# Moving the exchanged rows of a rotary embedding by transfers inside SBUF instead of by matrix products

## The chip, the core and the metric

The kernel runs on one core of a Trainium2 chip. The core has a matrix engine (TensorE, PE), a vector engine (VectorE, DVE), a scalar engine (ScalarE, ACT), a general engine (GpSimd, POOL) and a sequencer that issues transfers (SyncE, SP). Each engine works through its own list in order and waits on semaphores. The metric is the device time of one execution in microseconds (us), as the median of several runs; lower is better.

## What is computed

Two transformer blocks in float32 for 512 tokens of width 1024. The change concerns the first block's attention, whose queries and keys are normalised and then rotated by their position. Cut to what matters:

```
def partial_rope(x, pos):
    half = ROT_DIM // 2                      # 8 of 64 features of a head
    ang = pos[:, :, None, None] * inv        # inv: 8 frequencies
    x1, x2 = x[..., :half], x[..., half:ROT_DIM]
    rot = concat([x1 * cos(ang) - x2 * sin(ang), x2 * cos(ang) + x1 * sin(ang)])
    return concat([rot, x[..., ROT_DIM:]])

q  = partial_rope(rms_norm(q, q_norm_g), positions)
ks = partial_rope(rms_norm(k_sel, k_norm_g[1]), positions)
kw = partial_rope(rms_norm(k_win, k_norm_g[2]), positions)
```

Beside it the block has a pooling mixer (running means over 2, 4, 8 and 16 tokens), a compressed key and value path, three attention branches, gates, and a feed-forward part.

## The kernel before, in words

Activations are held transposed: features on the 128 partitions, the 512 tokens along the row. A weight matrix is read in chunks of 128 output features. SP loads a chunk into one of two halves of `w_raw`, ACT rounds it to `w_hi` (line 803), POOL or DVE forms the rest `w_lo` (line 570 on POOL, four pieces to a chunk), and PE forms three products for each of eight row tiles, high by high, low by high and high by low (lines 1724 to 1726). DVE then takes the result out of its PSUM bank. No planner runs: the order on each engine is the order in which the code is written, and the semaphores tie the engines together.

The stage around the change is called `fill1`. It holds 16 chunks for gates that are needed much later. Their products are not computed in one go, but spread, by the table `FILL1`, into the gaps of the small work that leads up to attention: `fill(step, n)` on PE runs the next few pieces, `serve(step, n)` on ACT, POOL and DVE does the part of the same chunks that is theirs. On DVE that is the copy of a finished chunk into `stage`, which SP stores to DRAM (line 597). In this stage SP's own list alternates a load (line 593) and a store.

The small work of the stage runs over six tiles n = 0 to 5 of 128 partitions, four of queries and two of keys. A tile holds two heads, one in each half of the partitions. For a tile ACT squares it, PE sums the squares (line 1942), ACT takes the inverse root (lines 892 and 895), and DVE scales the tile (line 1424, counted by `n_gain`); this document calls that step scale(n). Then `rotate(n)` follows. On PE it was a float32 product with the constant matrix `rot` (line 1907), which puts rows 8 to 15 of a head, negated, where rows 0 to 7 stand, and the other way round, and zero elsewhere. On DVE it is tile by cosine (line 1410, `nr_c`), product by sine (line 1412, `nr_s`, counted by `n_sin`), and their sum (line 1415, `n_sum`). rotate(n) stands on DVE behind scale(n+1). After the last tile, ACT computes a sigmoid and a SiLU, PE transposes the values (line 1823) and goes on with pieces of chunks.

POOL has pooling groups 0 and 1 in the same stage, each behind a chunk's `w_lo`, and behind chunk 5's it sets `pc_t` to zero (line 752). DVE has pooling groups 2 and 3 behind the six rotations: a copy (line 528), running sums (line 530) and three smaller steps each. Then comes the compressed key (line 1442, `kc_t`), and `yp_lo` (line 1458), which frees a PSUM bank for the pooling products of PE (line 1991).

Of the kernel before, what the change touches and what calls it, by code (L numbers as in the profile page):

```python
# [36 lines left out]
DH = 64  # L37
# [70 lines left out]
def constants():  # L108

    c = np.zeros((P, N_CONST), np.float32)  # L110
    p = np.arange(P)[:, None]
    m = np.arange(P)[None, :]

    def put(name, value):
        at, n = CONST[name]
        c[:, at:at + n] = value

    put("ident", p == m)
    put("ones", 1.0)
    put("halves", p // DH == m // DH)  # L120

    rot = np.zeros((P, P), np.float32)
    for half in (0, DH):
        for d in range(8):
            rot[half + d + 8, half + d] = -1.0
            rot[half + d, half + d + 8] = 1.0
    put("rot", rot)

    put("causal", np.where(np.arange(T)[None, :] - (T - P) <= p, 0.0, NEG))
    lev = np.zeros((P, 6, P), np.float32)  # L130
    for s in range(6):
        w = 2 ** s
        lev[:, s] = (p // (2 * w) == m // (2 * w)) & (p // w % 2 == 0) & (m // w % 2 == 1)
    put("level", lev.reshape(P, -1))
    put("decay", np.where((p // CH == m // CH) & (m >= p), 0.0, NEG))
    put("strict", m > p)
    pick = np.zeros((P, 2 * GH, P), np.float32)
    for h in range(GH):
        pick[h, h] = 1.0
        pick[32 + h, GH + h] = 1.0  # L140
        pick[DH + h, h] = 1.0
        pick[DH + 32 + h, GH + h] = 1.0
    put("pick", pick.reshape(P, -1))
    tok = (np.arange(NT)[None, :, None] * P + np.arange(P)[:, None, None])
    put("cmp", np.where(np.arange(NCMP)[None, None, :] * 16 + 31 <= tok, 0.0, NEG).reshape(P, -1))
    put("reset", np.arange(T)[None, :] % CH != 0)
    t = np.arange(16)
    put("count", np.stack([1.0 / np.minimum(t + 1, w) for w in (2, 4, 8, 16)]).reshape(1, -1))
    put("cmp_any", p >= 31)
    inv = np.zeros((P, 1), np.float32)  # L150
    freq = np.float32(500000.0) ** (-(np.arange(8, dtype=np.float32) * np.float32(2.0) / np.float32(16)))
    for half in (0, DH):
        inv[half:half + 8, 0] = freq
        inv[half + 8:half + 16, 0] = freq
    put("inv", inv)
    return c
# [48 lines left out]
def two_blocks(nc, t_in, out):  # L205
# [10 lines left out]
    with ctx:  # L216
# [6 lines left out]
        def sem(name):  # L223
            return ctx.enter_context(nc.semaphore(name))
# [208 lines left out]
        n_sq, n_ms, n_ln, n_inv, n_gain = (sem("n_" + x) for x in ("sq", "ms", "ln", "inv", "gain"))  # L433
        n_rot, n_cos, n_sin, n_sum = (sem("n_" + x) for x in ("rot", "cos", "sin", "sum"))
        l_sq, l_ms, l_ln, l_inv, l_out = (sem("l_" + x) for x in ("sq", "ms", "ln", "inv", "out"))
# [150 lines left out]
        def _(sp):  # L586
# [34 lines left out]

            def late(name, b, scratch, stage, between={}):

                n = INFO[name][0]
                for c in range(n):
# [3 lines left out]
                    if c >= 3:  # L629
                        store_late(b, scratch, stage, c - 3)  # L630

            def merge(name, b, last, late_, scratch, stage, first_gate, sg):
# [26 lines left out]
            for name, n, per, kt in STAGES:  # L659
                if name == "fill1":  # L660
                    late(name, 0, late1, stage1)
                elif name == "mix1":
# [58 lines left out]
        def _(pool):  # L721
# [20 lines left out]
            pool.memset(vc_nat[:, :, :], 0.0).then_inc(pad_zero, 1)  # L742
            pool.wait_ge(pad_zero, 3)
            serve = lows("fill1", FILL1, FILLED1)
# [53 lines left out]
        def _(act):  # L798
# [212 lines left out]
            act.wait_ge(c_pe, 4)  # L1011
            act.wait_ge(pad_zero, 3)
            act.activation(vc_nat[0:NCMP, :, :], banks[0:NCMP, BO + 1, 0:2 * DH].rearrange("p (a b) -> p a b", a=2),
# [149 lines left out]
        def _(dve):  # L1163
# [242 lines left out]
            def rotate(n):  # L1406
# [3 lines left out]
                dve.tensor_tensor(nr_c[:, n % 2, :], x, rope[:, 0, :], ALU.mult).then_inc(n_cos, 1)  # L1410
                dve.wait_ge(n_rot, n + 1)
                dve.tensor_tensor(nr_s[:, n % 2, :], bank(BT + n % 2), rope[:, 1, :], ALU.mult).then_inc(n_sin, 1)
                dve.wait_ge(n_cos, n + 1)
# [37 lines left out]

            dve.wait_ge(pad_zero, 3)
            for half in range(2):
# [262 lines left out]
        def _(pe):  # L1716
# [186 lines left out]

            def rotate(n):
                pe.wait_ge(n_gain, n + 1)
                wait(pe, n_sin, n - 1)
                pe.matmul(bank(BT + n % 2), const("rot"), p1[:, tiles[n], :], start=True, stop=True)\
                    .then_inc(n_rot, 1)

            def compress():  # L1910
# [28 lines left out]
            for n in range(6):  # L1939
                pe.wait_ge(n_sq, n + 1)  # L1940
                wait(pe, n_ln, n - 1)
                pe.matmul(bank(BS + n % 2), halves, nr_sq[:, n % 2, :], start=True, stop=True).then_inc(n_ms, 1)
                if n:
                    rotate(n - 1)
                fill("norm", n)
                if n == 0:
                    compress()
                elif n == 2:
                    add_parts()
            rotate(5)  # L1950
            pe.wait_ge(c_act, 2)
# [5 lines left out]
            pe.wait_ge(gates_ready, 1)  # L1957
            pe.wait_ge(n_sin, 5)
            for k in range(NT):
# [6 lines left out]
            pe.wait_ge(n_ln, 6)  # L1966
            pe.wait_ge(n_sin, 6)
            fill("compress", 1)
# [331 lines left out]
```

## Time and profile before

| | us |
|---|---|
| median of three runs | 1560.74 |
| lowest and highest of them | 1560.55, 1562.16 |
| the profiled execution, its own time | 1561.8 |
| its span, first to last instruction | 1560.0 |
| PE busy in the span | 1530.2 |
| DVE busy | 905.6 |
| ACT busy | 576.7 |
| POOL busy | 211.4 |

The profiled execution is one run beside the others, so its own time differs by about 1 us from their median; between span and time lie 1.8 us that no instruction fills. PE is busy nearly throughout, so what the kernel loses is to be looked for where PE stands still, and what an edit saves is worth its time only if it moves the end of that work. The rows were read over the stretch from 92 to 153 us, in which the six rotations and the pooling lie.

### The profile page before, as it was taken

The numbers are of one execution on the slowest core, as the hardware profiler recorded it, in microseconds if no ns is written. First come the engines' busy times: TensorE is split into PE (matmuls) and PEld (weight loads), VectorE is DVE, ScalarE is ACT, GpSimd is POOL, SyncE is SP. The second block draws the span as 40 slices with busy tenths as digits, with TensorE's granted clock in tenths as the row PEclk, the third lists the DMA queues.
The fourth block names the chain that finished last, engine by engine and source line by source line (L and its number), as shares of the span: only waits on it lengthen the run. The fifth ranks groups of instructions, "written<-read, shape, count | busy, mean of one in ns | idle before, by whom it ended". The sixth has DMA issues, their size and how long they took to land.

```text
span 1560.0 us, 21485 instructions
## 1 busy us (share of the span) xinstructions
PE 1530.2 (98%) x7704; PEld 1233.1 (79%) x7704; DVE 905.6 (58%) x1446; ACT 576.7 (37%) x885; POOL 211.4 (14%) x263
## 2 busy tenths in 40 slices
PE   9999999999999999999999999999999999999997
PEld 7876676788888888888788888777888888888885
DVE  6138666465666666333775753346566888887333
ACT  5234466444333333222326523236444233222221
POOL 2557212100000000000002462141100000000000
PEclk9999999999999999999999999999999999999998
DMA  6623112242322323222222351252432233223221
GB/s 209 224 75 101 62 42 89 109 146 86 106 94 94 105 85 126 93 93 78 94 95 102 112 149 41 96 209 82 147 123 95 94 96 101 99 94 120 93 93 72
DMA packets 58244, 164.72 MB, mean 106 GB/s; under 512 B 11952, under 2 KB 12344, under 8 KB 58048
## 3 DMA queue, kind: packets, MB, share of 16 engines
q1 hardware_dynamic: 52928, 158.07, 30.5%
q10 hardware_dynamic: 5248, 5.74, 1.2%
q8 instruction: 43, 0.70, 0.2%
q14 instruction: 25, 0.20, 0.0%
HBM read 148.83 MB, written 14.96 MB: 105 GB/s over the span
## 4 chain that ended last, share of the span: by engine, by line
PE 91%; DVE 3%; ACT 2%; DMA 2%; issue 1%; SPq 0%; POOL 0%; DVEq 0%; ACTq 0%
PE banks L1724 27%; PE banks L1725 26%; PE banks L1726 26%; PE banks L1823 2%; PE banks L1834 2%; PE banks L1865 2%; DMA X<-in_x 1%; ACT w_hi L803 1%; PE banks L2144 0%; PE banks L2108 0%; PE banks L2135 0%; PE banks L2124 0%; PE banks L2097 0%; PE banks L2064 0%; DMA w_raw<-in_w_mix 0%
## 5 line engine op out<-in xcount | busy, mean ns | idle before, releaser
L1724 PE MATMUL banks<-h_hi,w_hi 128*128 128x512 f32 x1312 | 525.9, 401 | 6.0 <-DVE stage L1188 2.0
L1726 PE MATMUL banks<-h_hi,w_lo 128*128 128x512 f32 x1312 | 512.1, 390 | 0.0
L1725 PE MATMUL banks<-h_lo,w_hi 128*128 128x512 f32 x1312 | 512.0, 390 | 0.0
L803 ACT ACTIVATE w_hi<-w_raw 128x1024 fp32r<-128x1024 f32 (+1 forms) x226 | 249.3, 1103 | 464.0 <-PE banks L1726 409.0
L1724 PEld LDWEIGHTS banks<-h_hi,w_hi 128*128 128x128 f32 x1312 | 246.6, 188 | 85.7 <-issue 23.6
L1726 PEld LDWEIGHTS banks<-h_hi,w_lo 128*128 128x128 f32 x1312 | 246.7, 188 | 52.3
L1725 PEld LDWEIGHTS banks<-h_lo,w_hi 128*128 128x128 f32 x1312 | 246.9, 188 | 51.0 <-issue 2.9
L562 DVE TENSOR_TENSOR w_lo<-w_raw,w_hi 128x1024 fp32r<-128x1024 f32 (+1 forms) x168 | 217.9, 1297 | 82.2 <-ACT w_hi L803 82.0
L570 POOL TENSOR_TENSOR w_lo<-w_raw,w_hi 128x256 fp32r<-128x256 f32 x232 | 182.4, 818 | 350.4 <-ACT w_hi L803 350.3
L1724 PE MATMUL banks<-act_hi,w_hi 128*128 128x512 f32 x352 | 136.9, 389 | 0.0
L1725 PE MATMUL banks<-act_lo,w_hi 128*128 128x512 f32 x352 | 136.9, 389 | 0.0
L1726 PE MATMUL banks<-act_hi,w_lo 128*128 128x512 f32 x352 | 136.9, 389 | 0.0
L1188 DVE TENSOR_TENSOR t_raw<-banks,rms_inv 128x512 f32<-128x512 f32 x66 | 45.6, 691 | 78.2 <-PE banks L1726 71.4
L1211 DVE TENSOR_TENSOR X<-X,banks 128x512 f32<-128x512 f32 (+1 forms) x32 | 22.0, 688 | 98.6 <-PE banks L1726 98.6
L875 ACT ACTIVATE act_hi<-t_gate 128x512 f32 (+1 forms) x44 | 27.8, 632 | 133.7 <-DVE t_gate L1280 133.7
L1724 PEld LDWEIGHTS banks<-act_hi,w_hi 128*128 128x128 f32 x352 | 66.1, 188 | 13.8
L1726 PEld LDWEIGHTS banks<-act_hi,w_lo 128*128 128x128 f32 x352 | 66.1, 188 | 13.8
L1725 PEld LDWEIGHTS banks<-act_lo,w_hi 128*128 128x128 f32 x352 | 66.1, 188 | 13.5
L912 ACT ACTIVATE at_p<-at_sm,cols 128x128 f32<-128x128 f32 (+2 forms) x96 | 52.9, 552 | 57.0 <-PE banks L1823 41.4
L758 POOL MEMSET x_inv<- 128x2048 f32 x1 | 1.8, 1812 | 518.5 <-DVE p2a L1188 518.5
L872 ACT ACTIVATE t_gate<-t_gate 128x512 f32<-128x512 f32 x44 | 27.9, 633 | 94.0 <-DVE t_gate L1256 94.0
L1724 PE MATMUL banks<-mix_hi,w_hi 128*128 128x512 f32 x128 | 49.8, 389 | 0.0
(299 smaller groups left out, 1742.0 us busy)
## 6 DMA issues: line engine op xcount, KB each, us to landing
w_raw<-in_w_up SPq DMA_DIRECT2D x88, 512.0 KB, 3.4
w_raw<-in_w_fill SPq DMA_DIRECT2D x44, 512.0 KB, 3.5
w_raw<-in_w_down SPq DMA_DIRECT2D x32, 704.0 KB, 4.0
late_scratch<-stage SPq DMA_DIRECT2D x44, 256.0 KB, 2.0
w_raw<-in_w_mix SPq DMA_DIRECT2D x16, 512.0 KB, 4.3
sg<-late_scratch SPq DMA_DIRECT2D x16, 512.0 KB, 3.8
w_raw<-in_w_out SPq DMA_DIRECT2D x16, 512.0 KB, 3.5
w_raw<-in_w_in SPq DMA_DIRECT2D x13, 512.0 KB, 3.5
```

Of the source, the lines that this page charges most:

```text
L562: eng.tensor_tensor(w_lo[:, c.slot, 0:kt * P], w_raw[:, c.slot, 0:kt * P], w_hi[:, c.slot, 0:kt * P], ALU.subtract).then_inc(lo_ready, PIECES)
L570: eng.tensor_tensor(w_lo[:, c.slot, cols], w_raw[:, c.slot, cols], w_hi[:, c.slot, cols], ALU.subtract).then_inc(lo_ready, 1)
L803: act.activation(w_hi[:, c.slot, 0:kt * P], w_raw[:, c.slot, 0:kt * P], ACT.Copy)\
L872: act.activation(t_gate[:, j, :], t_gate[:, j, :], ACT.Silu).then_inc(silu_done[b], 1)
L912: act.activation(a.p[:, s % 2, half, off:off + w], a.sm[:, half, off:off + w], ACT.Exp, bias=a.nbias[:, c:c + 1], scale=DH ** -0.5, accum_ ...
L1188: return dve.tensor_tensor(dst, src, rms_inv[:, :], ALU.mult)
L1724: pe.matmul(dst, w_h, hi[:, kr, :], start=first and n == 0, stop=False)
L1725: pe.matmul(dst, w_h, lo[:, kr, :], start=False, stop=False)
L1726: mm = pe.matmul(dst, w_l, hi[:, kr, :], start=False, stop=last and n == len(ks) - 1)
L1823: return pe.transpose(dst, src, ident[0:n, 0:n])
L1834: mm = pe.matmul(banks[:, BS + half, off:off + w], q_tile(j)[rows(half), i * P:(i + 1) * P], k_tile(j, b)[rows(half), 0:w], start=True, st ...
L1865: mm = pe.matmul(banks[rows(half), BO + j % 2, i * P:(i + 1) * P], v_tile(j, b, half, k), a.pt[u % 2][half][:, off + k * P:off + (k + 1) * P],
```

## The change

The six products with `rot` on PE go. In their place SP issues four transfers for each tile, inside SBUF, of 8 rows of 2 KB each: rows 8 to 15 of each head into rows 0 to 7 of `nr_s`, and the other way round (`partners`). They are counted by `rot_in`, one for each of the two halves of `nr_s`. All other rows of `nr_s` are set to zero once by POOL, and DVE multiplies `nr_s` by the sine table in place. The sign moves into the table: the frequencies of the first 8 rows are negated, which changes their sine and not their cosine. The matrix `rot` is still used for the compressed key, now without its minus.

```
-            rot[half + d + 8, half + d] = -1.0
+            rot[half + d + 8, half + d] = 1.0
-        inv[half:half + 8, 0] = freq
+        inv[half:half + 8, 0] = -freq
+            rope_tiles = (4, 5, 6, 7, KS, KW)
+            def partners(n):
+                sp.wait_ge(n_gain, n + 1)
+                sp.wait_ge(pad_zero, 4)
+                wait(sp, n_sum, n - 1)
+                for side in range(2):
+                    for first in (0, DH):
+                        to, of = first + 8 * side, first + 8 * (1 - side)
+                        sp.dma_start(nr_s[to:to + 8, n % 2, :], p1[of:of + 8, rope_tiles[n], :])                            .then_inc(rot_in[n % 2], 16)
...
+                    late(name, 0, late1, stage1, {3: several(0, 1), 4: several(3)}, {3: several(2), 4: several(4, 5)})
...
+            pool.wait_ge(rel_stored, 16)
+            pool.memset(nr_s[:, :, :], 0.0).then_inc(pad_zero, 1)
...
-                dve.wait_ge(n_rot, n + 1)
-                dve.tensor_tensor(nr_s[:, n % 2, :], bank(BT + n % 2), rope[:, 1, :], ALU.mult).then_inc(n_sin, 1)
+                dve.wait_ge(rot_in[n % 2], 64 * (n // 2 + 1))
+                dve.tensor_tensor(nr_s[:, n % 2, :], nr_s[:, n % 2, :], rope[:, 1, :], ALU.mult).then_inc(n_sin, 1)
...
-            def rotate(n):
-                pe.wait_ge(n_gain, n + 1)
-                wait(pe, n_sin, n - 1)
-                pe.matmul(bank(BT + n % 2), const("rot"), p1[:, tiles[n], :], start=True, stop=True)\
-                    .then_inc(n_rot, 1)
...
-                if n:
-                    rotate(n - 1)
...
-            rotate(5)
...
-            pe.wait_ge(n_sin, 5)
...
-            pe.wait_ge(n_sin, 6)
```

On PE, around the sums of squares of tiles 4 and 5 before (`nr_sq` holds the squares, `p_66` the tiles, `h_hi` and `w_hi` the operands of a chunk's products):

```order
L1942 MATMUL banks<-nr_sq,consts 128x512 [waits n_ln,n_sq]
L1907 MATMUL banks<-p_66,consts 128x512 [waits n_sin,n_gain]
L1724 MATMUL banks<-h_hi,w_hi 128x512 [waits lo_ready]
L1725 MATMUL banks<-h_lo,w_hi 128x512
L1726 MATMUL banks<-h_hi,w_lo 128x512
...
L1724 MATMUL banks<-h_hi,w_hi 128x512 [waits filled1,lo_ready]
```

And the same place in the changed kernel:

```order
L1959 MATMUL banks<-nr_sq,consts 128x512 [waits n_ln,n_sq]
L1747 MATMUL banks<-h_hi,w_hi 128x512 [waits lo_ready]
L1748 MATMUL banks<-h_lo,w_hi 128x512
L1749 MATMUL banks<-h_hi,w_lo 128x512
...
L1747 MATMUL banks<-h_hi,w_hi 128x512 [waits filled1,lo_ready]
```

Only the row of line 1907 is gone, with its wait for DVE; the pieces of the chunk stand as before.

On SP, from the first chunks of `fill1` on, the list before (`late_scratch` is the DRAM side of the stores):

```order
L593 DMA w_raw<-in_w_fill 128x1024 x4
L597 DMA late_scratch<-stage_101 128x512
L593 DMA w_raw<-in_w_fill 128x1024
L597 DMA late_scratch<-stage_101 128x512
L593 DMA w_raw<-in_w_fill 128x1024
```

And in the changed kernel, where line 633 is the transfer of 8 rows:

```order
L594 DMA w_raw<-in_w_fill 128x1024 x4
L633 DMA nr_s<-p_66 8x512 x8
L598 DMA late_scratch<-stage_101 128x512
L633 DMA nr_s<-p_66 8x512 x4
L594 DMA w_raw<-in_w_fill 128x1024
L633 DMA nr_s<-p_66 8x512 x4
L598 DMA late_scratch<-stage_101 128x512
L633 DMA nr_s<-p_66 8x512 x8
L594 DMA w_raw<-in_w_fill 128x1024
```

The 24 transfers stand between four loads and stores that were neighbours; the last load shown is that of chunk 5, which now stands behind the transfers of tile 5.

## Rows read from the trace of the kernel before

**Rows 1.** The page: shares of the span in the chain that ended last.
```profile
PE 91%; DVE 3%; ACT 2%; DMA 2%; issue 1%; SPq 0%; POOL 0%; DVEq 0%; ACTq 0%
```

**Rows 2.** Chain that ended last, 85 to 180 us: start, duration, what.
```profile
121.41 0.86 PE banks L1907 x2
...
140.40 0.69 DVE stage L1188
```

**Rows 3.** Timeline of PE: start, duration, what, idle before it and its releaser.
```profile
123.49 0.40 PE L1724 MATMUL banks<-h_hi,w_hi 128*128 128x512 f32 x1
...
131.72 0.66 PE L1823 MATMUL banks<-consts,p 128*128 128x128 f32 x4 [1.34 <-ACT hid_t L996]
...
152.67 1.96 PE L1991 MATMUL banks<-p,pool_w 128*128 128x512 f32 x4 [2.40 <-DVE yp_lo L1458]
```

**Rows 4.** Timeline of ACT: rounding of chunk 5.
```profile
133.86 1.06 ACT L803 ACTIVATE w_hi<-w_raw 128x1024 fp32r<-128x1024 f32 x1 [0.85 <-PE banks L1726]
```

**Rows 5.** Timeline of DVE: scale(2) to scale(5), the second stage copy, the last sum.
```profile
112.87 1.11 DVE L1424 SCALAR_TENSOR_TENSOR p<-p,params,nr_r 128x512 f32<-128x512 f32 x1 [0.67 <-ACT nr_r L895]
...
118.25 0.75 DVE L1424 SCALAR_TENSOR_TENSOR p<-p,params,nr_r 128x512 f32<-128x512 f32 x1 [1.42 <-ACT nr_r L895]
...
121.36 0.68 DVE L1188 TENSOR_TENSOR stage<-banks,rms_inv 128x512 f32<-128x512 f32 x1
122.74 1.09 DVE L1424 SCALAR_TENSOR_TENSOR p<-p,params,nr_r 128x512 f32<-128x512 f32 x1 [0.70 <-ACT nr_r L895]
...
127.22 0.75 DVE L1424 SCALAR_TENSOR_TENSOR p<-p,params,nr_r 128x512 f32<-128x512 f32 x1 [0.50 <-ACT nr_r L895]
...
132.47 1.13 DVE L1415 TENSOR_TENSOR p<-nr_c,nr_s 128x512 f32<-128x512 f32 x1
```

**Rows 6.** Groups of DVE, 92 to 153 us: count, busy us, mean ns, idle before.
```profile
L1415 DVE TENSOR_TENSOR p<-nr_c,nr_s 128x512 f32<-128x512 f32 x6 | 6.1, 1020 | 0.6
L1410 DVE TENSOR_TENSOR nr_c<-p,rope 128x512 f32<-128x512 f32 x6 | 5.8, 962 | 0.0
...
L1412 DVE TENSOR_TENSOR nr_s<-banks,rope 128x512 f32<-128x512 f32 x6 | 4.1, 680 | 0.0
```

**Rows 7.** Timeline of POOL: chunks 2, 3, 5, the zeroing, a chunk later.
```profile
109.46 3.42 POOL L570 TENSOR_TENSOR w_lo<-w_raw,w_hi 128x256 fp32r<-128x256 f32 x4 [11.16 <-ACT w_hi L803]
...
119.31 3.42 POOL L570 TENSOR_TENSOR w_lo<-w_raw,w_hi 128x256 fp32r<-128x256 f32 x4 [0.89 <-ACT w_hi L803]
...
135.00 4.31 POOL L570 TENSOR_TENSOR w_lo<-w_raw,w_hi 128x256 fp32r<-128x256 f32 x4 [0.79 <-ACT w_hi L803]
139.25 3.52 POOL L752 MEMSET pc_t<- 128x4096 f32 x1
...
164.83 2.83 POOL L570 TENSOR_TENSOR w_lo<-w_raw,w_hi 128x256 fp32r<-128x256 f32 x4 [13.35 <-ACT w_hi L803]
```

**Rows 8.** Timeline of DVE: the copies that open pooling groups 2 and 3.
```profile
134.41 0.42 DVE L528 COPY pool_pad<-p 128x512 f32<-128x512 f32 x1
...
141.01 2.04 DVE L528 COPY pool_pad<-p 128x512 f32<-128x512 f32 x1
```

**Rows 9.** Transfers: three groups with KB and us to landing, two stretches of SP.
```profile
w_raw<-in_w_fill SPq DMA_DIRECT2D x44, 512.0 KB, 3.5
...
a<-a_scratch SPq DMA_DIRECT2D x8, 16.0 KB, 2.0
x_inv<-inv_scratch SPq DMA_DIRECT2D x8, 16.0 KB, 3.7
...
122.75 0.33 SPq L593 DMA_DIRECT2D w_raw<-in_w_fill  x1
...
919.16 3.88 SPq L542 DMA_DIRECT2D x_inv<-inv_scratch  x8
```

**Rows 10.** Busy time by stretch: PE, PEld, DVE, ACT, POOL, granted clock, DMA.
```profile
9.00:10.00 1.00, 1.00 (x4) 0.81 (x3) 0.38 (x1) 0.66 (x1) 0.00 (x0) 0.50 0.80 174
130.00:132.00 2.00, 0.66 (x4) 0.28 (x4) 2.00 (x4) 1.64 (x3) 1.92 (x3) 1.00 0.00 0
```

More of the change, by code:

```diff
@@ L433, in two_blocks @@
         n_sq, n_ms, n_ln, n_inv, n_gain = (sem("n_" + x) for x in ("sq", "ms", "ln", "inv", "gain"))
-        n_rot, n_cos, n_sin, n_sum = (sem("n_" + x) for x in ("rot", "cos", "sin", "sum"))
+        n_cos, n_sin, n_sum = (sem("n_" + x) for x in ("cos", "sin", "sum"))
+        rot_in = [sem(f"rot_in{s}") for s in range(2)]
         l_sq, l_ms, l_ln, l_inv, l_out = (sem("l_" + x) for x in ("sq", "ms", "ln", "inv", "out"))
@@ L620, in place_inverses, with late @@
                 place(sp, x_inv, 0)
-            def late(name, b, scratch, stage, between={}):
+            rope_tiles = (4, 5, 6, 7, KS, KW)
[7 more added lines that the diff above has]
+                        sp.dma_start(nr_s[to:to + 8, n % 2, :], p1[of:of + 8, rope_tiles[n], :])                            .then_inc(rot_in[n % 2], 16)
+            def late(name, b, scratch, stage, between={}, behind={}):
                 n = INFO[name][0]
@@ L630, in late @@
                         store_late(b, scratch, stage, c - 3)
+                    if c in behind:
+                        behind[c]()
             def merge(name, b, last, late_, scratch, stage, first_gate, sg):
@@ L660, in _, with several, issue @@
                 if name == "fill1":
-                    late(name, 0, late1, stage1)
+                    def several(*tiles):
+                        def issue():
+                            for n in tiles:
+                                partners(n)
+                        return issue
+                    late(name, 0, late1, stage1, {3: several(0, 1), 4: several(3)}, {3: several(2), 4: several(4, 5)})
                 elif name == "mix1":
@@ L742, in _ @@
             pool.memset(vc_nat[:, :, :], 0.0).then_inc(pad_zero, 1)
-            pool.wait_ge(pad_zero, 3)
+            pool.wait_ge(rel_stored, 16)
+            pool.memset(nr_s[:, :, :], 0.0).then_inc(pad_zero, 1)
+            pool.wait_ge(pad_zero, 4)
             serve = lows("fill1", FILL1, FILLED1)
@@ L1011, in _ @@
             act.wait_ge(c_pe, 4)
-            act.wait_ge(pad_zero, 3)
+            act.wait_ge(pad_zero, 4)
             act.activation(vc_nat[0:NCMP, :, :], banks[0:NCMP, BO + 1, 0:2 * DH].rearrange("p (a b) -> p a b", a=2),
@@ L1450, in _ @@
             dve.wait_ge(c_dve, 3)
-            dve.wait_ge(pad_zero, 3)
+            dve.wait_ge(pad_zero, 4)
             for half in range(2):
```

## The prediction

> **What bounds the kernel now.** I read the page first: PE holds 91% of the chain that ended last [rows 1]. So the products that the change removes do lie on the path in name, and the question is whether their time reaches the end. For that I followed the chain through the stretch of the rotations, then the timelines of PE, ACT, DVE, POOL and SP there. Three things are to be seen.
>
> First, up to tile 4 the chain runs on PE through four of the six rotation products at 0.86 us each (the last of the four is shown, [rows 2]). The other two stand behind the last sum of squares. From there ACT carries the chain to the transposes, before which PE idles 1.34 us for ACT's `hid_t` [rows 3]. So two of six products lie in time that PE has to wait through anyway.
>
> Second, the chain leaves PE again at 140.40, where DVE copies a stage out [rows 2], and returns to it only at 152.67, where PE has waited 2.40 us for DVE's `yp_lo` [rows 3]. So whatever PE gains before 140 us must also be gained by DVE's pooling of group 3, or PE only waits longer at 152.67.
>
> Third, that pooling opens with a copy that took 2.04 us, where the same copy for group 2 took 0.42 [rows 8]. It began at 141.01 and ended at 143.05, just after POOL's zeroing of `pc_t` ended at 139.25 + 3.52 = 142.77 [rows 7]. I read this as DVE held by POOL for some 1.6 us. So the point that decides is the end of that zeroing: to move the end of the kernel, POOL must get there earlier.
>
> **The change, part by part.** The time of the end is the time before, plus what the zeroing's end moves, plus what DVE comes late for it.
>
> PE loses six products. Four on the path give 4 x 0.86 = 3.4 us at the last sum of squares, and the ACT chain behind it starts that much earlier. A little comes back: PE's first piece of chunk 3 stood at 123.49 and needs the stage copy that ended at 121.36 + 0.68 = 122.04 [rows 3, 5]; 1.45 us of room against 3.4 us of advance, while DVE itself moves forward, so I leave PE some 2 to 3 us ahead at the transposes. The other two products only lengthen PE's idle time there from 1.34 to 1.34 + 2 x 0.86 = 3.1 us.
>
> POOL is what counts. From chunk 2 to the zeroing it stands idle twice for ACT's `w_hi`, 0.89 us before chunk 3 and 0.79 before chunk 5 [rows 7]. ACT's part of these chunks waits for PE (chunk 5's for the end of chunk 3, [rows 4]), so with PE 2 us earlier both gaps can close: at most 0.89 + 0.79 = 1.68 us, although PE gains twice as much. The rest of POOL's time is its own work.
>
> Against that stands a cost that the trace shows in other instructions. DVE's product by the sine reads a PSUM bank and a table now, and takes 680 ns each time. After the change both inputs are in SBUF, like those of the product by the cosine and of the sum, of the same size, which take 962 and 1020 ns in the mean in this stretch [rows 6]. I take their mean, 991: 0.31 us more on each of six, 1.9 us on DVE. POOL pays as well: four pieces of `w_lo` take 2.83 us where DVE is hardly in the way, and 3.42 to 4.31 in this stretch [rows 7]. With two such DVE instructions in the four pieces of chunk 2 that is 0.59 / 2 = 0.3 us for each; I take 0.35. Of the six products by the sine, three (tiles 0, 2 and 5) fall beside POOL's `w_lo`, the others beside its pooling, where DVE is the one that waits. That is 3 x 0.35 = 1.05 us for POOL. It may be nothing, if POOL is always first, or 6 x 0.35 = 2.1.
>
> Here a rule bears on it. The Trainium skill, SBUF — State Buffer, section "Who interferes with whom", says that a DVE instruction with two SBUF inputs and a GpSimd instruction that reads SBUF exclude each other for a whole instruction. That speaks against the change, and the rows of line 1412 beside 1410 and 1415 agree with it. By the rule each product could wait a whole piece of `w_lo`, 2.83 / 4 = 0.71 us, which makes 4.2 us on DVE instead of 1.9.
>
> Net for the zeroing: 1.68 - 1.05 = 0.6 us earlier.
>
> Does DVE arrive in time? The rotations end at 132.47 + 1.13 = 133.60. In them DVE idles 0.67, 1.42, 0.70 and 0.50 us for ACT's inverse roots [rows 5], together 3.29, and an earlier PE takes those away. With the 1.9 us above, the rotations end 3.29 - 1.9 = 1.4 us earlier, and DVE comes to its copy at 141.01 - 1.4 = 139.6, while the zeroing ends at 142.77 - 0.6 = 142.1. So DVE has 2.5 us to spare, and that covers what the transfers may cost.
>
> The transfers. Eight small ones took SP 3.88 us to issue, 0.49 each [rows 9], so four start within 1.46 us. No transfer inside SBUF is in the trace. Those of the same 16 KB land in 2.0 us at best and 3.7 at worst [rows 9], both from DRAM; I take 2.0, since these have only 8 rows of 2 KB. That is 3.5 us from scale(n) to rows that have landed. Between them DVE has the rest of rotate(n-1), scale(n+1) and the product by the cosine to do, 0.96 + 0.99 + 1.02 + 0.92 (the mean of the four rows of line 1424, [rows 5]) + 0.96 = 4.8, less some 0.3 in which neighbours overlap: 4.5 us. So no wait at 2.0. At 3.7 DVE waits 0.7 us; a wait holds back the next scaling too, so it comes on every other tile, three times, 2.1 us, still inside the 2.5. The Trainium skill, DMA: Bandwidth & Descriptors, section "Anatomy of one DMA", puts a fixed 2 us on a transfer, mostly for the receipt of the write, which is heaviest for HBM; by that the waits are none, and the row of 2.0 us agrees with it where that of 3.7 does not.
>
> Queues that are passed: SP's load of chunk 5 stood at 122.75 [rows 9] and now waits for scale(5), which was at 127.22 + 0.75 and comes some 2 us earlier with the rest, then for the four issues of tile 5, so it starts near 128, and with the 3.5 us of such loads [rows 9] lands near 131.5. ACT needs it at 133.86 less the 2 us that PE is ahead, so it is just in time; a microsecond more would hold POOL's chunk 5 and with it the zeroing. The store of stage 0 and the load of chunk 4 move by 1 or 2 us into room of several. POOL's zeroing of `nr_s` lies in the 11.16 us in which POOL waits before chunk 2 [rows 7]; a quarter of the row of `pc_t`, 0.9 us, costs nothing.
>
> **Sum.** 0.6 us off the profiled execution's own 1561.8 gives 1561.2. That execution lay 1.06 us above the median of the runs, 1560.74, so against the median the forecast is 1560.1. After 152.67 everything hangs on PE and on loads that semaphores release, and moves with it. A difference under 0.2%, 3.1 us, is about what a measurement of this kernel can't tell from none.
>
> **Rivals.**
> - *The zeroing's full gain.* POOL pays nothing for the new SBUF reads: 1.68 us, 1559.1. For it speaks that POOL's pooling steps show no stretch beside DVE; against it the 3.42 and 4.31 of rows 7.
> - *PE's whole gain.* If DVE's copy comes before the zeroing starts (139.25 less 0.6 to 1.7), it isn't held, and up to PE's 3.4 us arrive: 1557.3. That asks DVE to be 3.3 us early, all its idle time and no cost of the SBUF inputs. Rows 6 speak against it.
> - *The transfers take the place of the products, and the kernel is slower.* DVE waits at the product by the sine. It decides from where three waits exceed the 2.5 us: 3 x (L - 3.0) > 2.5, a landing of L = 3.8. At L = 5.0 it is 3 x 2.0 - 2.5 - 0.6 = 2.9 us more, 1563.6. The slowest 16 KB row, 3.7, is at its edge; that these four share one queue with loads of 512 KB speaks for it, that DRAM takes no part against.
> - *Nothing arrives.* POOL pays 2.1 us and no gap is left: 0.4 us more, 1561.2. The same follows if PE's clock drops in the longer idle time: at the opening it was granted 0.50, which is 1.2 GHz, after PE had waited for its inputs, while at 130 to 132, with a third of the time busy, it was 1.00 [rows 10]. The lost time would lie where PE waits anyway.
>
> **How the numbers follow.** The forecast (within 0.8 us of 1560.1) has 0.42, the zeroing's full gain 0.15, nothing arrives 0.20, PE's whole gain 0.09, the slower one 0.14. The range leaves out the greater part of PE's whole gain and of the slow tail, 1558.0 to 1563.0. Faster by over 0.2% takes PE's whole gain, 0.09; slower by over 0.2% needs L above 5 and gets 0.10 of the 0.14; the rest, 0.81, is within 0.2%.
>
> **What the profile after would show.** Right: four products fewer on PE's chain and the idle time before the transposes near 3 us; line 1435's product by the sine near 1 us instead of 0.68; POOL's two gaps gone and its zeroing 0 to 1.7 us earlier; DVE's copy for group 3 still long and ending with the zeroing; PE still waiting for `yp_lo`. Wrong: a product by the sine that starts late behind a transfer, a landing of 4 us or more, chunk 5's `w_hi` waiting for its load, or a copy for group 3 of 0.42 us, which would mean that DVE was there before POOL.

## The result, and the profile after

The changed kernel takes 1564.87 us in the median of 12 runs (1562.33 to 1568.13). The kernel before, run beside it 12 times, takes 1562.63 (1560.55 to 1566.21). The ratio is 1.0015 with an interval of 1.0008 to 1.0022: a little slower, and above the range of 1558.0 to 1563.0. The profiled execution took 1564.24 us over a span of 1562.4, against 1561.8 and 1560.0 before. About 1.9 us of the distance from the forecast is its base: the three runs that it started from had a median of 1560.74, the twelve have 1562.63 (1562.63 - 1560.74 = 1.89). Set against the twelve, 2.24 us more would lie just inside the range, whose top stood 2.26 above its base; the direction would be wrong all the same. The rest, 0.6 us forecast as gained and 2.2 us measured as lost, is to be explained.

The chain that ended last has the same shape [rows 1]; only a per cent went from DMA to DVE; the 2.4 us have to be looked for in one stretch.

```profile
PE 91%; DVE 4%; ACT 2%; DMA 1%; issue 1%; POOL 0%; SPq 0%; DVEq 0%; ACTq 0%
```

To compare times across the two traces they are counted from the last copy out of PSUM ahead of the rotations. It stands at 92.66 us in the kernel before and at 92.22 in the one after, in the timelines of DVE:

```profile
92.66 0.69 DVE L1188 TENSOR_TENSOR p<-banks,rms_inv 128x512 f32<-128x512 f32 x1 [4.75 <-PE banks L1726]
```

```profile
92.22 0.69 DVE L1211 TENSOR_TENSOR p<-banks,rms_inv 128x512 f32<-128x512 f32 x1 [4.75 <-PE banks L1749]
```

So a row of after is "later" by its difference in time plus 0.44 us. First two groups of DVE over 92 to 135 us after the change, the products by the sine and the scalings, in the columns of [rows 6]:

```profile
L1435 DVE TENSOR_TENSOR nr_s<-nr_s,rope 128x512 f32<-128x512 f32 x6 | 7.1, 1182 | 0.3 <-DMA nr_s<-p 0.3
L1447 DVE SCALAR_TENSOR_TENSOR p<-p,params,nr_r 128x512 f32<-128x512 f32 x6 | 6.4, 1064 | 10.1 <-ACT nr_r L918 10.1
```

The product by the sine went from 680 to 1182 ns in the mean, 3.0 us over the six. The transfers themselves hardly hold DVE: 0.3 us in all. Next the chain of waits after the change, where it leaves PE at the first and third rotation:

```profile
109.34 1.15 DVE nr_s L1435
...
112.38 0.47 PE banks L1747
...
118.46 1.71 DVE nr_s L1435
```

The four products of 0.86 us are gone from the chain [rows 2], and DVE's longer ones stand in it instead: PE now waits for stage copies that come behind them. Now POOL. Two of its pooling steps before, the copy and the last sum of group 1, and then its timeline after:

```profile
122.67 0.61 POOL L528 COPY pool_pad<-p 128x512 f32<-128x512 f32 x1
...
128.74 1.28 POOL L536 TENSOR_TENSOR p<-pool_pad,p 128x512 f32<-128x512 f32 x1
```

```profile
109.05 3.86 POOL L571 TENSOR_TENSOR w_lo<-w_raw,w_hi 128x256 fp32r<-128x256 f32 x4 [10.29 <-ACT w_hi L826]
...
119.69 4.04 POOL L571 TENSOR_TENSOR w_lo<-w_raw,w_hi 128x256 fp32r<-128x256 f32 x4
123.67 1.07 POOL L529 COPY pool_pad<-p 128x512 f32<-128x512 f32 x1
...
129.95 1.77 POOL L537 TENSOR_TENSOR p<-pool_pad,p 128x512 f32<-128x512 f32 x1
...
136.57 3.89 POOL L571 TENSOR_TENSOR w_lo<-w_raw,w_hi 128x256 fp32r<-128x256 f32 x4 [0.51 <-ACT w_hi L826]
140.41 3.52 POOL L775 MEMSET pc_t<- 128x4096 f32 x1
...
149.48 3.34 POOL L571 TENSOR_TENSOR w_lo<-w_raw,w_hi 128x256 fp32r<-128x256 f32 x4 [1.25 <-ACT w_hi L826]
```

Its idle time before chunk 3 is gone and that before chunk 5 is 0.51 us instead of 0.79 [rows 7], together 1.17 us gained. But the zeroing of `pc_t` starts at 140.41, which is 1.60 us later counted as above (48.19 against 46.59). So POOL's own work grew by 1.60 + 1.17 = 2.8 us. The `w_lo` of chunks 2 to 5 took 16.06 us instead of 15.26, 0.8 more; nearly all of the rest, 1.9, is in the pooling steps: a copy of 0.61 takes 1.07, a last sum of 1.28 takes 1.77. The copy that opens DVE's group 3 still ends just behind the zeroing [rows 8], in DVE's timeline after, where a stage copy that waits for PE stands ahead of it:

```profile
132.59 0.81 DVE L1435 TENSOR_TENSOR nr_s<-nr_s,rope 128x512 f32<-128x512 f32 x1 [0.33 <-DMA nr_s<-p]
133.50 1.03 DVE L1438 TENSOR_TENSOR p<-nr_c,nr_s 128x512 f32<-128x512 f32 x1
...
141.67 0.69 DVE L1211 TENSOR_TENSOR stage<-banks,rms_inv 128x512 f32<-128x512 f32 x1 [0.45 <-PE banks L1749]
142.28 1.93 DVE L529 COPY pool_pad<-p 128x512 f32<-128x512 f32 x1
```

That stage copy starts 1.71 us later than before (49.45 after the mark, against 47.74 [rows 2]), for a reason on PE that is shown below. So two delays of about one size meet at the copy for group 3: it starts 1.71 us later, and the zeroing that holds it ends 1.60 us later.

SP and ACT show the queue that the transfers lengthen; chunk 5's load [rows 9] starts at 131.29, and ACT waits 3.31 us for it:

```profile
123.16 8.08 SPq L633 DMA_DIRECT2D nr_s<-p  x8
131.29 0.49 SPq L594 DMA_DIRECT2D w_raw<-in_w_fill  x1
```

```profile
135.44 1.06 ACT L826 ACTIVATE w_hi<-w_raw 128x1024 fp32r<-128x1024 f32 x1 [3.31 <-DMA w_raw<-in_w_fill]
```

Last PE, with the rows that answer to [rows 3]: the idle time ahead of the transposes, the next transposes, the pooling products of groups 2 and 3, and the score products behind them:

```profile
130.37 1.11 PE L1846 MATMUL banks<-consts,p 128*128 128x128 f32 x4 [3.09 <-ACT hid_t L1019]
...
136.29 0.60 PE L1846 MATMUL banks<-consts,p 128*128 128x128 f32 x4
...
153.79 3.35 PE L2003 MATMUL banks<-p,pool_w 128*128 128x512 f32 x4 [2.52 <-DVE yp_lo L1481]
...
158.37 3.68 PE L2013 MATMUL banks<-kc_two,p 128*128 128x62 f32 x32
```

The pooling products start 1.56 us later than before (61.57 against 60.01) and take 3.35 us instead of 1.96, so the score products behind them come 2.97 us later: 66.15 against 63.18. The rows of the next transposes and of the score products before are

```profile
134.98 0.60 PE L1823 MATMUL banks<-consts,p 128*128 128x128 f32 x4
...
155.84 3.68 PE L2001 MATMUL banks<-kc_two,p 128*128 128x62 f32 x32
```

Why they take longer is in the busy time by stretch after (PE, PEld, DVE, ACT, POOL, granted clock, DMA): the clock fell to 0.50, which is 1.2 GHz, both behind the idle time at the transposes and behind that at the pooling products. Before, it was 1.00 at 130 to 132 [rows 10], and also from 132 to 136 and from 152 to 156.

```profile
130.00:136.00 6.00, 5.63 (x16) 4.57 (x17) 5.53 (x8) 1.47 (x4) 5.92 (x5) 0.50 0.47 141
152.00:154.00 2.00, 0.21 (x1) 0.24 (x2) 1.94 (x4) 0.00 (x0) 0.82 (x2) 0.80 0.47 154
154.00:156.00 2.00, 2.00 (x3) 0.94 (x4) 0.31 (x1) 0.12 (x1) 0.00 (x0) 0.50 0.65 240
```

The first of the two drops is not hidden in a wait: PE is busy for 5.63 of its 6 us. The first transposes start 0.91 us earlier than before (38.15 after the mark, against 39.06), the next ones 1.75 us later (44.07 against 42.32). The chain of waits that ended last runs through PE's products at half clock, and from there through the stage copy to DVE's copy for group 3.

### The profile page after: what moved, and what is told of

Its sections match the earlier page's. It is cut to its first block, busy times and chain, and to the rows that moved or that the text cites. A ratio compares the mean times of both kernels' runs of the same rounds, so it can differ in the third digit from the quotient of the medians.

```text
span 1562.4 us, 21486 instructions
## 1 busy us (share of the span) xinstructions
PE 1529.3 (98%) x7692; PEld 1232.4 (79%) x7692; DVE 910.3 (58%) x1446; ACT 577.3 (37%) x885; POOL 215.1 (14%) x264
## 4 chain that ended last, share of the span: by engine, by line
PE 91%; DVE 4%; ACT 2%; DMA 1%; issue 1%; POOL 0%; SPq 0%; DVEq 0%; ACTq 0%
PE banks L1747 27%; PE banks L1749 26%; PE banks L1748 26%; PE banks L1846 2%; PE banks L1857 2%; PE banks L1888 2%; PE banks L2156 0%; DMA w_raw<-in_w_in 0%; ACT w_hi L826 0%; PE banks L2120 0%; PE banks L2147 0%; PE banks L2136 0%; PE banks L2109 0%; PE banks L2076 0%; DMA w_raw<-in_w_mix 0%
```

## The experiments

The theory that came out of these rows: DVE and POOL get in each other's way more often once the product by the sine reads SBUF, POOL comes late with the zeroing, and the zeroing holds DVE. Its rivals: the late load, the clock, and the slower products themselves. Where an expectation names a stretch, it is the time from the mark above to the score products in the profiled execution, 63.18 us before and 66.15 after. All ratios are to the kernel before, run on the same chip in the same series; the intervals are 95%.

**One part of the change at a time.** Only the product by the sine reads SBUF, where POOL has set `nr_s` to zero, and the products on PE stay:

```diff
-  dve.tensor_tensor(nr_s[:, n % 2, :], bank(BT + n % 2), rope[:, 1, :], ALU.mult)
+  dve.tensor_tensor(nr_s[:, n % 2, :], nr_s[:, n % 2, :], rope[:, 1, :], ALU.mult)
```

> The kernel before, with all its rotation products, but the product by the sine reads the zeroed nr_s instead of the PSUM bank (so the exchanged rows are left out of the result). Theory: VectorE and GpSimd hold each other up as after the change, the product by the sine takes 1.0 to 1.2 us instead of 0.68, the zeroing of pc_t ends 1.0 to 1.6 us later than before, and the stretch of 63.18 us becomes 64.2 to 64.9. Rivals, that the transfers or the missing products cost it: 63.2 us.

Measured: 1567.4 us, 1.0028 (1.0018 to 1.0038). In the median this part alone costs more than the whole change, though the two intervals overlap. The stretch is 69.15 us, beyond the expected 64.2 to 64.9: the pooling products start 3.20 us later than before, and behind them another 2.77 us are lost at a granted clock of 0.50 (154 to 160). The zeroing is 0.76 us later, not 1.0 to 1.6. DVE and POOL of this kernel show how:

```profile
139.62 3.16 DVE L534 TENSOR_SCALAR pool_pad<-pool_pad 128x496 f32<-128x496 f32 x1
```

```profile
130.12 8.92 POOL L570 TENSOR_TENSOR w_lo<-w_raw,w_hi 128x256 fp32r<-128x256 f32 x8
138.98 3.52 POOL L754 MEMSET pc_t<- 128x4096 f32 x1
```

POOL runs chunks 4 and 5 without a pause and then zeroes from 138.98 to 142.50. DVE's scaling of group 2, which took 0.84 us before, begins at 139.62 and ends at 142.78: the zeroing now catches a step of group 2, and delays with it all that follows in groups 2 and 3.

Only the products of tiles 2 to 5 go, without transfers:

```diff
-  pe.matmul(bank(BT + n % 2), const("rot"), p1[:, tiles[n], :], ...).then_inc(n_rot, 1)
+  if n < 2:
+      pe.matmul(bank(BT + n % 2), const("rot"), p1[:, tiles[n], :], ...).then_inc(n_rot, 1)
```

> The kernel before with the rotation products of tiles 2 to 5 left out (tiles 0 and 1 are still formed, and the later tiles read their results again, so the rotation of four tiles is not computed). Measure: the stretch from the last copy of the first projection on VectorE to the first score product on TensorE, 63.18 us before (92.66 to 155.84) and 66.15 after the change (92.22 to 158.37). Theory, that the loss is the SBUF inputs of the product by the sine, a late load and a clock drop: without the products alone GpSimd closes its two gaps, and the stretch is 61.5 to 62.5 us, or about 1.4 more if the clock drops at the pooling products of groups 2 and 3. Rival, that the missing products themselves cost it all through the clock of TensorE: 64.5 us or more.

Measured: 1563.87 us, 1.0007 (0.9997 to 1.0018): no gain from work that leaves PE is seen. The stretch is 66.94 us, not the 61.5 to 62.5, or 1.4 more, of the theory. The zeroing does start earlier (137.23), and for just that reason it meets the scaling of group 2. DVE, POOL and PE:

```profile
136.72 4.29 DVE L534 TENSOR_SCALAR pool_pad<-pool_pad 128x496 f32<-128x496 f32 x1
```

```profile
137.23 3.52 POOL L752 MEMSET pc_t<- 128x4096 f32 x1
```

```profile
150.68 0.41 PE L1989 MATMUL banks<-kc_t,consts 128*128 128x31 f32 x2 [3.46 <-DVE kc_t L1442]
152.95 3.75 PE L1993 MATMUL banks<-p,pool_w 128*128 128x512 f32 x4 [1.86 <-DVE yp_lo L1458]
```

What PE saved it spends waiting, 3.46 and 1.86 us, and then runs at half clock (granted 0.50 from 152 to 158). Of the 3.76 us that the stretch is longer than before, 1.17 are the later start of the pooling products and 2.59 are lost behind it, so the rival, the clock, has a part in it.

The 24 transfers alone, with DVE waiting for them, on top of the products:

```diff
+  sp.dma_start(nr_s[to:to + 8, n % 2, :], p1[of:of + 8, rope_tiles[n], :]).then_inc(rot_in[n % 2], 16)
...
+  dve.wait_ge(rot_in[n % 2], 64 * (n // 2 + 1))
```

> The kernel before, with its products and a product by the sine that reads PSUM, plus the 24 transfers at the places where the change puts them, on which VectorE waits as it does after the change (nothing reads what they bring). Theory: they cost only what the late load of chunk 5 costs, 0 to 1 us, stretch 63.2 to 64.2. Rival, that the transfers and SyncE's longer list are the main cost: 65 us or more.

Measured: 1565.15 us, 1.0013 (1.0003 to 1.0022). The stretch is 65.76 us, above the 63.2 to 64.2 of the theory and in the rival's "65 us or more": the pooling products start 0.89 us later, and 1.69 us more are lost behind that, at a clock that fell again (0.50 from 154 to 156). Its product by the sine, which still reads PSUM, takes 0.68 us. The late load is plain in ACT's timeline and in POOL's; that it alone makes the delay is not shown:

```profile
135.17 1.06 ACT L825 ACTIVATE w_hi<-w_raw 128x1024 fp32r<-128x1024 f32 x1 [2.36 <-DMA w_raw<-in_w_fill]
```

```profile
136.31 3.48 POOL L572 TENSOR_TENSOR w_lo<-w_raw,w_hi 128x256 fp32r<-128x256 f32 x4 [2.76 <-ACT w_hi L825]
```

The three parts sum to 0.48%, the change to 0.15%. They don't add up. The rows suggest why, each moves the zeroing against DVE's steps and PE's waits against the clock; no run shows the sum term by term.

**Taking the zeroing away from DVE.** It is put ahead of POOL's chunk 2, in the 10 us in which POOL is idle:

```diff
+  pool.wait_ge(c_pe, 1)
+  pool.memset(pc_t[:, :, :], 0.0).then_inc(blk_zero, 1)
   serve = lows("fill1", FILL1, FILLED1)
   ...
-  pool.wait_ge(c_pe, 1)
-  pool.memset(pc_t[:, :, :], 0.0).then_inc(blk_zero, 1)
```

In the kernel before:

> The kernel before with GpSimd's zeroing of pc_t moved ahead of chunk 2, into the time in which it waits. Theory, that VectorE's copy for pooling group 3 is held until that zeroing ends: the copy takes 0.4 to 0.9 us instead of 2.04 and the stretch of 63.18 us becomes 61.6, which is 1.6 us or 0.1% of the whole. Rival, that the copy is slow for another reason: 2.04 us again and 63.2.

Measured: 1561.41 us, 0.9989 (0.9979 to 0.9998). Both copies take 0.42 us, as expected, but the stretch is 64.52 us and not 61.6. `kc_t` is written 2.07 us earlier (54.83 after the mark, against 56.90), yet PE, busy with its chunks, comes to the products that read it at 57.14, where it came at 57.20 before. So the pooling products start only 0.37 us earlier, and here they run at half clock:

```profile
151.89 3.65 PE L1991 MATMUL banks<-p,pool_w 128*128 128x512 f32 x4 [2.20 <-DVE yp_lo L1458]
```

In the kernel after:

> The kernel after, with the zeroing of pc_t put ahead of POOL's chunk 2, into the 10 us in which POOL stands idle. Theory (DVE's copy for group 3 is held by the zeroing, and so everything that makes POOL late reaches PE): that copy takes 0.42 us instead of 1.93, yp_lo comes at least 1.5 us earlier, and the time goes from 1.0015 of the kernel before to 1.0005 or less. Rival (POOL isn't what holds the end; the rotations' slower products on DVE are): DVE's copy is short but yp_lo comes less than 0.7 us earlier, and the time stays within 0.0004 of 1.0015.

Measured: 1562.69 us, 0.9997 (0.9989 to 1.0006), clear of the 1.0015 of the kernel after. The copy for group 3 takes 0.81 us, and the pooling products start 1.5 us earlier, here without a drop of the clock:

```profile
152.37 1.95 PE L2003 MATMUL banks<-p,pool_w 128*128 128x512 f32 x4 [2.20 <-DVE yp_lo L1481]
```

In this execution the half clock behind the transposes was also over sooner (1.00 from 134 on, where the kernel after has 0.50 up to 136), and the copy for group 3 starts 0.43 us earlier, as its stage copy need not wait for PE. So of the 1.5 us the zeroing has the greater part, and not all. In the kernel sine_from_sbuf:

> The kernel sine_from_sbuf (the sine product reads SBUF, the products stay; 1.0028 of the kernel before), with the zeroing of pc_t put ahead of POOL's chunk 2. What is left out: the product by the sine multiplies zeros in place of the exchanged rows. Theory (the slower products on DVE and POOL cost little by themselves; the price is that the zeroing then holds DVE's scaling of group 2, L534, for 3.16 us): that scaling takes 0.84 us, the score products come at least 3 us earlier than in sine_from_sbuf, and the time is 1.0000 to 1.0008 of the kernel before. Rival (the slower products themselves reach the end): the time stays at 1.002 or more.

Measured: 1562.71 us, 0.9999 (0.9990 to 1.0008), where it was 1.0028 with the zeroing in its old place. Its products by the sine are as slow as they were (1.21 to 1.75 us each), but the steps of groups 2 and 3 are short:

```profile
139.56 0.42 DVE L534 TENSOR_SCALAR pool_pad<-pool_pad 128x496 f32<-128x496 f32 x1
...
141.55 0.42 DVE L528 COPY pool_pad<-p 128x512 f32<-128x512 f32 x1
```

The stretch is 62.88 us, 6.3 less than in sine_from_sbuf. So the slower products reach the end for the most part through the zeroing. But the kernel before, too, came out lower with the early zeroing. Set against zero_early, 0.9989, the change is still 0.0008 dearer with the zeroing out of the way, about the width of the intervals, where it was 0.0015 dearer with the zeroing in place. How much of its loss comes through the zeroing alone is therefore not resolved.

**The late load.** The load of chunk 5 is issued ahead of the last eight transfers:

```diff
-  late(..., {3: several(0, 1), 4: several(3)}, {3: several(2), 4: several(4, 5)})
+  late(..., {3: several(0, 1), 4: several(3), 5: several(4, 5)}, {3: several(2)})
```

> The kernel after, with SP's load of chunk 5 issued ahead of the transfers of tiles 4 and 5, not behind them. Theory (the late load holds POOL's zeroing): w_hi of chunk 5 no longer waits 3.31 us for its load, POOL's 0.51 us before chunk 5 is gone, the zeroing of pc_t starts 0.5 us earlier than the 140.41 of the kernel after, and the time goes from 1.0015 of the kernel before to about 1.0012. First rival (an earlier zeroing catches an earlier one of DVE's operations): it starts before DVE's scaling of group 2 (L535, 0.84 us) does, that scaling then takes 3 to 4 us, PE waits over 3 us for kc_t, and the time is 1.002 or more. Second rival (the load doesn't matter): 1.0015 with the zeroing where it was.

Measured: 1565.66 us, 1.0017 (1.0008 to 1.0026). The load is in time and POOL's pause before chunk 5 is gone, and the zeroing starts 0.3 us earlier; the time is none the better. Both rivals are half right: the load brings nothing, and a POOL without pauses takes from DVE, though at another step than expected.

```profile
131.45 8.59 POOL L571 TENSOR_TENSOR w_lo<-w_raw,w_hi 128x256 fp32r<-128x256 f32 x8
139.99 3.52 POOL L775 MEMSET pc_t<- 128x4096 f32 x1
143.48 8.14 POOL L571 TENSOR_TENSOR w_lo<-w_raw,w_hi 128x256 fp32r<-128x256 f32 x8
```

```profile
140.11 0.69 DVE L537 TENSOR_TENSOR p<-pool_pad,p 128x512 f32<-128x512 f32 x1
...
141.44 2.35 DVE L529 COPY pool_pad<-p 128x512 f32<-128x512 f32 x1
...
148.38 0.84 DVE L535 TENSOR_SCALAR pool_pad<-pool_pad 128x496 f32<-128x496 f32 x1
...
149.87 1.16 DVE L537 TENSOR_TENSOR p<-pool_pad,p 128x512 f32<-128x512 f32 x1
```

Chunks 6 and 7 now follow each other without the 1.25 us of pause that the kernel after has there, and three late steps of group 3 run beside them in 0.84, 0.58 and 1.16 us. In the kernel after the first two fall into that pause and the third starts as it ends, and they take 0.42, 0.18 and 0.69:

```profile
148.80 0.42 DVE L535 TENSOR_SCALAR pool_pad<-pool_pad 128x496 f32<-128x496 f32 x1
...
149.47 0.69 DVE L537 TENSOR_TENSOR p<-pool_pad,p 128x512 f32<-128x512 f32 x1
```

**The clock.** Two products whose result is not used fill PE's wait ahead of the pooling products:

```diff
   pe.matmul(banks[:, BT, 0:NCMP], const("rot"), kc_t[:, :], start=True, stop=True).then_inc(c_pe, 1)
+  for _ in range(2):
+      pe.matmul(bank(BO), const("rot"), p1[:, VS, :], start=True, stop=True)
```

> The kernel before, with two more products of the 128x512 f32 kind (0.86 us each) on PE in the 2.40 us in which it waits for yp_lo ahead of the pooling products of groups 2 and 3; their result is not used. Theory (in most executions of the kernel before PE's clock falls to one half at those products, though it didn't in the one profiled): clock 1.00 there, those products 1.96 us, and the time 0.9990 to 0.9995 of the kernel before. Rival (the clock falls there only in the changed kernels): 1.0000, or a little more where the two products reach past the wait.

Measured: 1561.92 us, 0.9995 (0.9987 to 1.0004): not told apart from none. Its runs lie closer together, 1561.04 to 1563.36 in 12, where the 35 of the kernel before beside them reach from 1559.34 to 1566.44.

> The kernel after, with the same two products on PE in its 2.52 us of waiting for yp_lo. Theory (1.4 of the 2.97 us by which the scores come later is the clock at the pooling products): those products take 1.96 us instead of 3.35, the clock stays at 1.00, and the time goes from 1.0015 of the kernel before to about 1.0006. Rival (the time lost to the clock lies where PE waits anyway, as the prediction had it): the clock is 1.00 and the time still 1.0015.

Measured: 1564.53 us, 1.0010 (1.0002 to 1.0019). PE's timeline shows the clock term gone:

```profile
154.11 1.96 PE L2005 MATMUL banks<-p,pool_w 128*128 128x512 f32 x4 [0.18 <-DVE yp_lo L1481]
```

The row gives back 1.39 us; the median moves by 0.0005, 0.8 us, with intervals that overlap. So the clock is a part of the loss in the profiled execution, and how large a part in the median stays open.

The list of runs says more, since it holds the mean granted clock of each run. Of the 12 runs of the kernel after, 11 have 0.995 or less; of the 98 runs of the kernel before in the three series of the experiments, 30. Among runs of one mean clock the two kernels are close: at 0.995, 1564.67 us (6 runs) against 1564.34 (20 runs); at 0.994, 1565.96 (4) against 1565.23 (7). So most of the 2.24 us between the medians goes along with a lower mean clock after the change. That is a connection and not a cause shown: the rows have the clock fall where PE has waited, so both may come from one delay, and no run keeps the clock up everywhere. The 12 runs of the kernel before that were taken beside the change have no clock on record.

Four more products fill PE's wait ahead of the transposes:

```diff
+  if n == 5:
+      pe.matmul(bank(BT), const("rot"), p1[:, VS, :], start=True, stop=True)
...
+  for _ in range(3):
+      pe.matmul(bank(BT), const("rot"), p1[:, VS, :], start=True, stop=True)
```

> The kernel after, with four more products of 0.86 us on PE in the 3.09 us in which it waits ahead of the transposes of the values; their result is not used. Theory (the half clock of 130 to 136 makes PE late, and through it chunk 5 and the zeroing): the clock stays at 1.00, the stage copies come about 0.7 us earlier, and the time goes from 1.0015 of the kernel before to 1.0010 or less. Rival (what is late there is chunk 5's load and POOL, not PE): the clock stays at 1.00 and the time is within 0.0003 of 1.0015.

Measured: 1566.91 us, 1.0022 (1.0012 to 1.0031), which is not told apart from 1.0015 and no gain. The clock stays at 1.00 there, and PE's next transposes start 1.83 us earlier than in the kernel after (42.24 after the mark, against 44.07). But the copy for group 3, which starts 0.36 us earlier, is held until the zeroing ends as it was. ACT and so POOL's chunk 7 are earlier too, and again DVE runs beside a POOL without pause, its last sum taking 1.16 us; PE waits longer for `kc_t`, and at the pooling products the clock falls after all:

```profile
144.47 8.14 POOL L571 TENSOR_TENSOR w_lo<-w_raw,w_hi 128x256 fp32r<-128x256 f32 x8
```

```profile
152.37 0.41 PE L2003 MATMUL banks<-kc_t,consts 128*128 128x31 f32 x2 [2.71 <-DVE kc_t L1465]
154.75 3.75 PE L2007 MATMUL banks<-p,pool_w 128*128 128x512 f32 x4 [1.97 <-DVE yp_lo L1481]
```

So each of the two delays at that copy is enough to hold it: in the kernel after PE is as late as the zeroing, and with PE in time the zeroing is left.

**Together.** The kernel before with the early zeroing and the two products, and the kernel after with both and the earlier load:

> The kernel before, with both helps together: the zeroing of pc_t ahead of POOL's chunk 2 (0.9989 alone) and two more products on PE in its wait ahead of the pooling products (0.9995 alone). Theory (the two are different terms and add up): copies of 0.42 us, products of 1.96 us at a clock of 1.00, and 0.9980 to 0.9988 of the kernel before. Rival (with the zeroing gone PE's own order sets the time of the score products): 0.9989 or more.

> The kernel after, with the load of chunk 5 ahead of the transfers of tiles 4 and 5, the zeroing of pc_t ahead of POOL's chunk 2, and the two more products on PE. Theory (the zeroing was what held the end, and the clock the rest): 0.9985 to 0.9995 of the kernel before, about the same as before_zero_gap or a little slower. Rival (the removed products then reach the end after all): faster than before_zero_gap by 1 us or more.

Measured: 1562.33 us, 0.9999 (0.9990 to 1.0008), and 1563.07 us, 1.0000 (0.9991 to 1.0009). Both lie above what was expected. The two helps don't add up in the medians, and after_all is not told apart from before_zero_gap; the rival that the removed products then reach the end is not borne out. The one version whose interval lies below 1 is zero_early, by its edge, and before_zero_gap, which has the same early zeroing, does not repeat it. A version that is surely better than the kernel before was not found.

## Why the prediction was wrong

- **The step that failed** is "Net for the zeroing: 1.68 - 1.05 = 0.6 us earlier". Measured: 1.60 us later. The term that was mis-sized is what POOL pays, 2.8 us instead of 1.05. On `w_lo` it paid 0.8, about as put; 1.9 more it paid on its pooling steps, which the prediction had put at nothing, since it held that beside the pooling DVE is the one that waits. Both wait. POOL's pauses gave 1.17 instead of 1.68, because chunk 5's load came late.
- **PE's lead** was sized at 2 to 3 us at the transposes and was 0.9 (38.15 after the mark, against 39.06 [rows 3]): without its own products PE waits for the stage copies that stand on DVE behind the longer products by the sine.
- **The clock** is the second step that failed. The prediction put the time lost by a drop at the transposes where PE waits anyway. The drop came, but the lost time lay in products that follow without a wait, and made PE 1.75 us late at the next transposes. And what follows 152.67 was said to move with it: it did not, as the clock at the pooling products added 1.39 us.
- **The sine products** were sized at 991 ns and took 1182, 3.0 us instead of 1.9 for the six, below the 4.2 of the bound. The scalings stretched too, from 868 to 1064 ns. So the rotations ended 1.4 us later (134.53, 42.31 after the mark, against 133.60, 40.94) and not 1.4 us earlier; DVE's idle time for inverse roots shrank from 13.2 to 10.1 us, by 3.1, as forecast.
- **In sum**, 1561.2 for the profiled execution, plus 2.2 for the copy that the zeroing lets go 1.60 us later instead of 0.6 earlier, plus 1.4 for the clock, less 0.44 for the earlier start of the stretch, is 1564.4; it took 1564.24. That the sum closes does not show that the zeroing is the cause of the 2.2, as PE's lateness behind the transposes is about as large at the same copy. That the zeroing matters is shown by after_zero_early and sine_zero_early; how the loss in the medians divides between it and the clock stays open.
- **The deciding point was half right**: the copy for group 3 is held until the zeroing ends, and PE's saving doesn't reach the end. But it is not the only point. In zero_early the hold is gone altogether and the pooling products start only 0.37 us earlier, since PE's own work comes next; so an earlier end of the zeroing arrives in full only if PE stays ahead by as much. Nor was it seen that the same zeroing, come earlier, catches an earlier step: products_out, where it starts 1.13 us earlier, shows that the rival "full gain" would not simply have come. "PE's whole gain" was not tested.
- **The transfers** land as put, in about 2.0 us in the chain of load_ahead: DVE waits once, for 0.33 us. (The slowest transfers of 16 KB in the trace before, `y_inv` on ACT's queue, landed in 3.9 us and not 3.7 as the prediction read; nothing came to hang on it.) Their issue is not as put: four took SP 2.65 us, 0.66 each (its timeline is below), not 0.49; and with tile 5 scaled at 128.18 instead of some 126, the load of chunk 5 was not "just in time". That ACT waits for it was named ahead as a sign of being wrong: it waited 3.31 us, and rounded chunk 5 2.0 us later than before (43.22 after the mark, against 41.20 [rows 4]). It cost POOL 0.51 us, and load_ahead shows that curing it brings nothing.

```profile
113.48 2.65 SPq L633 DMA_DIRECT2D nr_s<-p  x4
```

- Of the rivals, "nothing arrives" comes nearest: it lets POOL pay 2.1 us and gain 1.68, where POOL paid 2.8 and gained 1.17. It too put the clock's loss where PE waits anyway. The slower rival names a loss of 2.9 us, near the measured 2.2, but by chance: its slow transfers did not come.

## What to carry to other kernels

Idle time of POOL beside a busy DVE is not free to be closed: DVE's late steps ran short in such a pause in the kernel after, and long without it in load_ahead and idle_filled. Before pricing an operand that moves from PSUM to SBUF, list what the other of the two engines runs beside it, and let both pay. And look for the one long instruction on POOL (here a zeroing of 3.5 us that could stand 35 us earlier): what it catches depends on a microsecond, so small edits upstream shift the result until it is moved. Where several paths are within a microsecond of each other, as here PE's own work and the zeroing, curing one shows the next, and a forecast has to follow each of them.

## What the runs showed of the hardware

- The zeroing, which only writes, held DVE's copies (2.35 us instead of 0.41) and scalings (4.29 instead of 0.84) until its end, but let pass a sum of two SBUF inputs: 0.69 us at 140.11 beside the zeroing of 139.99 in load_ahead. The Trainium skill, SBUF — State Buffer, section "Who interferes with whom", says that copies and scalar forms of DVE in their two-port modes and GpSimd shut each other out for a whole instruction, while two SBUF inputs contend only with a GpSimd instruction that reads SBUF; these rows agree.
- A half clock after PE's wait for `yp_lo` did not come each time: a wait of 2.40 us was followed by 1.00 in the kernel before and one of 2.52 us by 0.50 in the kernel after, one of 2.20 us by 1.00 in after_zero_early and by 0.58 over the four microseconds behind it in zero_early, whose pooling products took 3.65 us.
- The clock could be kept up with products that nobody reads: it was 1.00 at the pooling products in before_gap_filled and after_gap_filled and behind the transposes in idle_filled. No kernel was measurably faster for it.
